# Key projection of twelve prior tiles from high and low halves, in a hybrid decoder layer on eight cores

**Profiler page.** How to read it: one execution, slowest core, us unless ns; L and a number is a source line. 1 busy time by engine, 2 the same in 40 slices (tenths; PEclk the granted TensorE clock), 3 DMA queues, 4 the chain that set the end, 5 groups by cost and what they waited for, 6 DMA issues and landing times.

```text
span 540.7 us, 8866 instructions; the slowest of 8 cores (531.9 to 540.7 us)
## 1 busy us (share of the span) xinstructions
PE 502.5 (93%) x3504; PEld 452.5 (84%) x3504; DVE 299.9 (55%) x531; ACT 258.2 (48%) x513; POOL 65.4 (12%) x89
## 2 busy tenths in 40 slices
PE   1989898999999898998998699999999999999787
PEld 1767786886887787886997499999999999999687
DVE  1275427351753602867974866666666663443784
ACT  2355654764646433122756565444455444444561
POOL 0000000040041503481100100000000000101300
PEclk9989898999999998999999699999999999999899
DMA  7898454353322443242273045555555555555331
GB/s 201 278 303 290 161 188 162 105 206 105 130 79 79 122 133 98 78 154 82 85 239 125 32 152 167 188 191 169 186 188 170 190 187 170 187 184 169 116 109 52
DMA packets 28730, 83.96 MB, mean 155 GB/s; under 512 B 4112, under 2 KB 7024, under 8 KB 28688
## 3 DMA queue, kind: packets, MB, share of 16 engines
q1 hardware_dynamic: 28688, 83.39, 46.8%
HBM read 82.02 MB, written 1.47 MB: 154 GB/s over the span
## 4 chain that ended last, share of the span: by engine, by line
PE 83%; DVE 6%; ACT 4%; DMA 4%; issue 1%; SPq 1%; POOL 0%; DVEq 0%; ACTq 0%
PE ps L1739 54%; PE ps L1816 8%; PE ps L1787 7%; DMA xk_raw<-in_x_tok 3%; PE ps L1799 2%; PE ps L1795 1%; PE ps L1756 1%; DMA w_raw<-in_w 1%; PE ps L1710 1%; DVE mix L1372 1%; PE ps L1802 1%; PE ps L1839 1%; ACT wh L967 1%; PE ps L1934 1%; PE ps L1762 1%
## 5 line engine op out<-in xcount | busy, mean ns | idle before, releaser
L1739 PE MATMUL ps<-xh,wh 128*128 128x264 f32 (+1 forms) x624 | 184.0, 295 | 9.0 <-DVE xl L1381 8.5
L1319 DVE TENSOR_TENSOR wl<-w_raw,wh 128x1024 fp32r<-128x1024 f32 x106 | 132.3, 1250 | 87.4 <-ACT wh L967 87.0
L1739 PE MATMUL ps<-xl,wh 128*128 128x264 f32 (+1 forms) x624 | 180.5, 289 | 0.0
L1739 PE MATMUL ps<-xh,wl 128*128 128x264 f32 (+1 forms) x624 | 180.3, 289 | 0.0
L1739 PEld LDWEIGHTS ps<-xh,wh 128*128 128x128 f32 x624 | 120.3, 193 | 11.3 <-issue 9.0
L967 ACT ACTIVATE wh<-w_raw 128x1024 fp32r<-128x1024 f32 x106 | 111.2, 1051 | 31.0 <-PE ps L1739 23.9
L1739 PEld LDWEIGHTS ps<-xl,wh 128*128 128x128 f32 x624 | 120.4, 193 | 0.4
L1739 PEld LDWEIGHTS ps<-xh,wl 128*128 128x128 f32 x624 | 119.8, 192 | 0.0
L1787 PE MATMUL ps<-klw,xt_raw 128*128 128x272 f32 x224 | 58.0, 415 | 11.0 <-DMA xt_raw<-in_x_ch 10.9
L1787 PEld LDWEIGHTS ps<-klw,xt_raw 128*128 128x128 f32 x224 | 44.2, 202 | 22.5 <-issue 12.8
L1816 PE MATMUL ps<-kt,xk 128*128 128x256 f32 x224 | 52.9, 391 | 1.6 <-DVE ptl L1420 1.6
(11 more groups left out here) (227 smaller groups left out, 578.8 us busy)
## 6 DMA issues: line engine op xcount, KB each, us to landing
w_raw<-in_w SPq DMA_DIRECT2D x106, 512.0 KB, 3.6
xk_raw<-in_x_tok SPq DMA_DIRECT2D x14, 512.0 KB, 4.8
xk<-in_x_tok SPq DMA_DIRECT2D x28, 256.0 KB, 2.9
xt_raw<-in_x_ch SPq DMA_DIRECT2D x13, 512.0 KB, 3.8
x<-in_x SPq DMA_DIRECT2D x2, 784.0 KB, 12.0
kl_raw<-in_w_kl SPq DMA_DIRECT2D x2, 544.0 KB, 8.5
out_y<-x SPq DMA_DIRECT2D x8, 132.0 KB, 1.7
xt_raw<-in_x_ch SPq DMA_DIRECT2D x2, 256.0 KB, 9.2
```

What stands on the lines that cost most here:

```text
L1319: V.tensor_tensor(wl[s][:], w_raw[s], wh[n % LARGE][:].bitcast(f32), ALU.subtract).then_inc(w_lo, 1)
L1739: mm = MM(out, w[a][:, at * P:at * P + P], o[b], start=(first and x_ == 0), stop=(last and x_ == 2), skip_group_check=True)
```

**Starting point.**

| what | before |
| --- | --- |
| median of 3 runs | 541.17 us (540.72 to 541.73) |
| the profiled execution's own time | 542.5 us |
| its span on the slowest core (core 0) | 540.7 us |
| spans of the 8 cores | 531.9 to 540.7 us |
| TensorE busy (matmuls) | 502.5 us, 93% |
| VectorE busy | 299.9 us, 55% |
| ScalarE busy | 258.2 us, 48% |
| chain that ended last, by engine | PE 83%, DVE 6%, ACT 4%, DMA 4% |
| that chain, key projection (L1787) | 7% |

**Task.**

```python
hn = rmsnorm(x, w_pre_mix)
z = hn @ w_in                                   # k_g: 256 columns, lr_g: 16 columns, and others
log_a = log_sigmoid(lr_g @ gla_gate_up + gla_gate_b) / 16
# per chunk:  S = S * exp(G_last) + einsum(k * exp(G_last - G), v),  G = cumsum(log_a)
```

**Patch.** The tiles of index 2 to 13 are projected from halves. ScalarE copies the tile's x to f32r (the high half), VectorE subtracts that from x in place (the low half), and the 272 columns of weights are split once in the same way. TensorE then makes three products for each of the 8 blocks: high by high, high by low, low by high. Tiles 0 and 1 stay as they were.

```diff
+WHOLE = 2
@@ schedule(), iteration j == 0, behind add("p1rs", 0)
+            add("klparts")
+            add("p1x", 2)
@@ schedule(), every iteration
         if j == 1:
             apply_and_split("X")
         if j + 2 < PRE:
             add("p1sq", j + 2)
+            if j:
+                add("p1x", j + 2)
         if 0 <= j - 2 < PRE:
             add("p1la", j - 2)
@@ buffers (xt_raw and klw keep their size; xtl and kll lie on top of them)
-        klw = r("klw", [P, KM, KL])
-        xt_raw = [r(f"xt_raw{s}", [P, KM * P]) for s in range(XT_RING)]
+        kll = r("kll", [P, KM, KL], f32r)
+        klw = r("klw", [P, KM, KL], at_=0)
+        klh = r("klh", [P, KM, KL], f32r)
+        xth = [r(f"xth{s}", [P, KM * P], f32r) for s in range(2)]
+        xt_at = r.used()
+        xtl = [r(f"xtl{s}", [P, KM * P], f32r) for s in range(XT_RING)]
+        xt_raw = [r(f"xt_raw{s}", [P, KM * P], at_=xt_at + s * KM * P * 4) for s in range(XT_RING)]
@@ ScalarE
+                elif what == "p1x":
+                    act.wait_ge(xt_in[i % XT_RING], 16 * (i // XT_RING + (i % XT_RING > 0)))
+                    if i >= WHOLE + 2:
+                        act.wait_ge(t_kl, i - 1)
+                    A_(xth[s][:], xt_raw[i % XT_RING][:], ACT.Copy).then_inc(a_xth, 1)
...
+                elif what == "klparts":
+                    act.wait_ge(v_klw, HB)
+                    act.wait_ge(a_klw, HB)
+                    for h in range(2):
+                        ks = slice(HB * h, HB * h + HB)
+                        A_(klh[:, ks, :], klw[:, ks, :], ACT.Copy).then_inc(a_klh, 1)
@@ VectorE
+                if what == "p1x":
+                    dve.wait_ge(a_xth, i - WHOLE + 1)
+                    V.tensor_tensor(xtl[i % XT_RING][:], xt_raw[i % XT_RING][:], xth[s][:].bitcast(f32), ALU.subtract
+                                    ).then_inc(v_xtl, 1)
...
+                elif what == "klparts":
+                    for h in range(2):
+                        ks = slice(HB * h, HB * h + HB)
+                        dve.wait_ge(a_klh, h + 1)
+                        dve.wait_ge(t_kl, WHOLE)
+                        V.tensor_tensor(kll[:, ks, :], klw[:, ks, :], klh[:, ks, :].bitcast(f32), ALU.subtract
+                                        ).then_inc(v_kll, 1)
@@ TensorE, p1a
-                    if i:
+                    if i >= WHOLE:
+                        pe.wait_ge(v_kll, 2)
+                        pe.wait_ge(v_xtl, i - WHOLE + 1)
+                    elif i:
                         pe.wait_ge(xt_in[i % XT_RING], 16 * (i // XT_RING + (i % XT_RING > 0)))
                     wait(pe, v_kt, i - 3)
                     for k in range(KM):
+                        if i >= WHOLE:
+                            xx, ww = (xth[s], xtl[i % XT_RING]), (klh, kll)
+                            for x_, (a, c) in enumerate(THREE):
+                                mm = MM(ps[:, b, 0:KL], xx[a][:, k * P:k * P + P], ww[c][:, k, :],
+                                        start=(k == 0 and x_ == 0), stop=(k == KM - 1 and x_ == 2))
+                            continue
```

More of the change, by code:

```diff
@@ L556, in build @@
         a_klw, v_klw = sem("a_klw"), sem("v_klw")
+        a_klh, v_kll, a_xth, v_xtl = sem("a_klh"), sem("v_kll"), sem("a_xth"), sem("v_xtl")
         xt_in = [sem(f"xt_in{s}") for s in range(XT_RING)]
@@ L1276, in step @@
                            ).then_inc(a_klw, 1)
-                elif what in ("p1sq", "p1rs", "p1lr", "p1b", "p1l", "p1d"):
+                elif what == "klparts":
[4 more added lines that the diff above has]
+                        A_(klh[:, ks, :], klw[:, ks, :], ACT.Copy).then_inc(a_klh, 1)
+                elif what in ("p1sq", "p1x", "p1rs", "p1lr", "p1b", "p1l", "p1d"):
                     p1(what, *a)
@@ L1386, in p1 @@
                 s = i % 2
-                if what == "p1rs":
+                if what == "p1x":
+                    dve.wait_ge(a_xth, i - WHOLE + 1)
+                    V.tensor_tensor(xtl[i % XT_RING][:], xt_raw[i % XT_RING][:], xth[s][:].bitcast(f32), ALU.subtract
+                                    ).then_inc(v_xtl, 1)
+                elif what == "p1rs":
                     c = slice(2 * i, 2 * i + 2)
@@ L1652, in step @@
                                         ).then_inc(v_klw, 1)
-                elif what in ("p1rs", "p1la", "p1d"):
+                elif what == "klparts":
[5 more added lines that the diff above has]
+                                        ).then_inc(v_kll, 1)
+                elif what in ("p1x", "p1rs", "p1la", "p1d"):
                     p1(what, *a)
```

**Outcome.** The kernel now needs 5.3% more time.

The kernel takes 570.6 us in the median of 4 executions (569.7, 570.2, 571.1 and 592.2); the kernel before takes 541.45 us. The ratio is 1.053 (95% interval 1.0497 to 1.0562), so the change makes it 5.3% slower, by some 29 us. The ratios of this document, and the times of the experiments, are of executions in which the two dies of the chip ran alike; in the one of 592.2 us one die ran at a lower clock.

A forecast was written before the change was run, and what follows sets the result against it. TensorE was the limit before, but the in-order queues of ScalarE and VectorE were expected to make it wait. 541.2 + 9 + 11 - 3 = 558, plus about 2 for the clock: 560 us, range 548 to 571.

The forecast's parts named there:

- The passes: On TensorE, 24 passes replace 16 f32 ones: each of twelve tiles would save about 0.68 us, 8.2 us in all.
- The start: Index 3's halves queue behind the core's own x and Square; projection starts near 44.3, not 32.69: about 9 us lost.
- The loop: In iterations la queues behind copy and subtraction: five or six tight, about +2 us each (+11); four slack (-3).
- The clock: Stalls of TensorE may lower its clock and add about 2 us.
- The other side: The queues have slack enough and only the passes count: 541.2 - 8.2 = 533 us; chance of faster 0.05.

**Why the prediction was right in its course and short by a third.**

The prediction was 560 us with a range of 548 to 571; the kernel takes 570.6 us, 29 us above the kernel before where 19 were forecast. It lies 0.4 us inside the upper end of the range, so the width of the range, and not the sum, held it. The main cause of the loss is the place of the new splitting steps in the in-order lists of ScalarE and VectorE: with the same steps moved ahead of the core's own x (index 3) and to the end of each iteration (the rest), the kernel takes 543.3 us, 1.0021 of the time before (1.0007 to 1.0036). Only the order differs between that kernel and the changed one.

- **The passes.** Forecast: 24 short passes for 16 f32 ones, about 3.0 us for 3.67 us of a tile. Right: at the full clock the chain shows 3.03 us for a tile, in the kernel with both moves, a saving of 0.64 us where 0.68 was put. It decides nothing, because TensorE isn't the limit where it waits.
- **The start.** Forecast: the halves of index 3 are queued behind the splitting of the core's own x and the Square, the projection starts at 44.3 us instead of 32.69, and about 9 us are lost. Measured: it starts at 43.29, and the first unit of the core's own projections behind it ends at 53.40 instead of 42.72 us, 10.7 us later. With that one step moved ahead the time is 560.9 us, about 10 us less. Right in the mechanism and nearly in the size, in part by luck: the start was 1 us too late in the forecast, and the projection took 5.78 us where about 3.0 were counted. That it could be slow stood in the trace before, where the projection at 32.69 us took 5.54 us at a granted clock of 0.70. "The Trainium skill", page "PSUM — Partial Sum Buffer", section "Engine vs sequencer instructions", says that the queues of ScalarE and VectorE are strictly first in, first out. The trace agrees: the copy for index 3 begins at 40.85 us, right behind the Square at 39.81, though TensorE had been idle since 33.6 us.
- **The loop.** Forecast: the logarithm la comes behind a copy and a subtraction, about 2 us later in five or six iterations, 11 us in all, less 3 for iterations with slack. Measured: TensorE's waits for la grow from 3.5 to 11.6 us, six of them. With la put ahead of the split the kernel takes 557.1 us, 13 us less. The step is right in its mechanism. But the forecast looked at la alone. The attention scores come from the same lists, behind the same steps, and their waits grew from 1.5 to 6.6 us on VectorE and from 0.9 to 2.4 on ScalarE; moving the splits behind these too gave some 5 us more (551.8 us). So two errors partly offset each other: the waits for la grew by 8.1 us where 11 were put, and 6.6 us of waits for scores were left out.
- **The clock, the step that failed.** It was put in at "about 2" us. The granted clock fell from 0.94 to 0.83 from 32 us to the first decay sum, and from 0.97 to 0.91 in the loop. TensorE's busy time from 32 us on rose by 2.4 us where the passes alone would have cut it by about 7 (eleven tiles, 3.67 against 3.03 us): by this estimate some 9 us went to the clock. That is the larger part of the 10 us that the forecast lacked. That the clock goes with the waits was shown at one of them: with matmuls of no use in the wait of 9.7 us, the projection behind it took 3.26 us instead of 5.78, and the granted clock was 1.00 instead of 0.70. "The Trainium skill", page "TensorE: Matmul & The Clock Gate", section "What's actually happening", puts it that "the default state is throttled, and activity releases the throttle"; these two numbers agree.

The sum on core 0: waits grew by 22 us and idle time by 24.6 us in all, busy time by 2.4; together the 27 us by which its span grew. The other side, 533 us if only the passes counted, isn't reached even where the waits are taken away: at 543.3 us the passes' gain doesn't show in the slowest core. In the mean of the eight cores the stretch from the first to the last decay sum was 3.6 us shorter than before, but it began 1.8 us later, and the mean clock was 0.977 instead of 0.983. What delays the start and brings the clock down there stays open.

**What to carry to other kernels.**

When a change takes work from the engine that limits and gives some to engines with room, don't count their busy share; look at where the new steps stand in their lists and what the limiting engine waits for behind them. Here the position of eleven copies and eleven subtractions, each about 1.0 to 1.4 us long, cost 27 us; the remedy was another order of the same steps. Follow every consumer further down the same list, not only the next one, and add the low clock after each new wait, which here, by estimate, took more than the saving in passes gave (some 9 us against 7).

**What the runs showed of the hardware.**

A projection of 24 f32r passes with 272 columns took 3.03 us at a granted clock of 1.00 and 5.78 us after a wait of 9.7 us, when the granted clock from 42 to 49 us was 0.50: the engine ran at the lower of its two levels, 1.2 instead of 2.4 GHz. With forty useless f32 matmuls of 128 columns in that wait, 9.20 us in the trace, the granted clock was 1.00 from 32 to 56 us. A wait of some 2 us, too, was followed by slow work: behind the wait of 2.24 us that ended at 93.02 us the next unit of 24 passes took 3.60 us instead of 2.92, with a granted clock of 0.72 from 93 to 99 us.
